# An Exp issued behind the gates in every slot, one reciprocal for both head groups ahead of the second residual half, and GpSimd's division ahead of its retention mixing, in a hybrid decoder layer

**Profiler page.** The page is one execution under the profiler, slowest core; times in us unless marked ns, Lnnn a source line. Parts: engine busy times, 40 slices in busy tenths (PEclk is TensorE's granted clock), DMA queues, the critical chain, the costliest instruction groups (busy, mean ns, idle before and its releaser), DMA issues.

```text
span 299.9 us, 7066 instructions; the slowest of 8 cores (296.1 to 299.9 us)
## 1 busy us (share of the span) xinstructions
PE 265.4 (88%) x1734; PEld 130.2 (43%) x1734; DVE 177.0 (59%) x543; ACT 198.0 (66%) x385; POOL 173.3 (58%) x194
## 2 busy tenths in 40 slices
PE   0766979787798999999999999999999997998975
PEld 0623445434253545454545454545454543344431
DVE  0544555526597575758484847584848485575651
ACT  1936348985857767676767676868566689487730
POOL 2126664434893939393938484857574747767830
PEclk9997989999999999999999999999999999899997
DMA  6999999999999776776797865797461525234521
GB/s 166 280 334 311 301 319 327 242 168 278 293 139 250 200 166 205 142 224 129 200 159 175 182 173 171 159 199 157 124 162 57 161 55 160 59 123 120 150 86 70
DMA packets 62983, 55.30 MB, mean 184 GB/s; under 512 B 44288, under 2 KB 46432, under 8 KB 62944
## 3 DMA queue, kind: packets, MB, share of 16 engines
q1 hardware_dynamic: 61888, 53.80, 68.7%
q0 software_dynamic: 1056, 1.05, 2.3%
HBM read 37.14 MB, written 8.39 MB: 152 GB/s over the span
## 4 chain that ended last, share of the span: by engine, by line
PE 65%; DMA 8%; ACT 7%; issue 7%; DVE 6%; POOL 3%; SPq 1%; POOLq 0%; ACTq 0%; DVEq 0%
PE p_b L471 38%; PE p_b L683 16%; DMA s_xs<-x 5%; DMA s_st<-w_in 3%; POOL s_Pbf L1247 3%; PE p_b L551 3%; PE p_b L483 2%; ACT s_w_in_bf L767 1%; PE p_b L636 1%; ACT s_Pff L866 1%; DVE s_w_out_bf L980 1%; PE p_b L639 1%; PE p_b L588 1%; DVE s_ys L1065 1%; PE p_b L602 1%
## 5 line engine op out<-in xcount | busy, mean ns | idle before, releaser
L471 PE MATMUL p_b<-s_w_in_bf,s_xT 128*128 128x512 bf16 (+1 forms) x688 | 150.2, 365 | 6.6 <-DVE s_xT L985 3.1
L471 PEld LDWEIGHTS p_b<-s_w_in_bf,s_xT 128*128 128x128 bf16 x688 | 63.5, 99 | 68.4 <-issue 15.3
L683 PE MATMUL p_b<-s_w_out_bf,s_mT 128*128 128x512 bf16 x256 | 61.4, 395 | 0.2 <-DMA s_mT<-s_mixed 0.2
L1247 POOL TENSOR_TENSOR s_Pbf<-s_Pff,s_EBc 128x512 bf16<-128x512 f32 x32 | 39.9, 1269 | 24.7 <-ACT s_Pff L866 24.6
L1256 POOL TENSOR_TENSOR s_mixed<-s_ys,s_gates 128x512 bf16<-128x512 f32 x16 | 20.3, 1267 | 44.5 <-ACT s_gates L846 40.3
L866 ACT ACTIVATE s_Pff<-p_b,s_mtmp 128x512 f32<-128x512 f32 x54 | 35.4, 686 | 11.6 <-POOL s_Pbf L1247 11.4
L683 PEld LDWEIGHTS p_b<-s_w_out_bf,s_mT 128*128 128x128 bf16 x256 | 25.3, 101 | 33.0 <-issue 6.6
L1032 DVE TENSOR_TENSOR s_sT<-p_b,s_par 128x256 bf16<-128x256 f32 x32 | 12.1, 419 | 31.9 <-PE p_b L588 31.9
L1095 DVE TENSOR_TENSOR s_xr<-p_b,s_xr 128x512 f32<-128x512 f32 x32 | 22.0, 689 | 14.0 <-PE p_b L683 13.4
L1247 POOL TENSOR_TENSOR s_Pbf<-s_Pff,s_EBp 128x512 bf16<-128x512 f32 x22 | 27.8, 1284 | 0.0
L866 ACT ACT_TABLE_LOAD x11 | 14.1, 1283 | 20.1 <-PE p_b L551 20.0
(11 more groups left out here) (107 smaller groups left out, 376.4 us busy)
## 6 DMA issues: line engine op xcount, KB each, us to landing
s_xs<-x SPq DMA_DIRECT2D x16, 512.0 KB, 5.6
s_xr<-x SPq DMA_DIRECT2D x16, 512.0 KB, 5.8
out<-s_xr SPq DMA_DIRECT2D x32, 256.0 KB, 2.5
s_st<-w_in SPq DMA_DIRECT2D x9, 512.0 KB, 14.0
s_rt<-rope SPq DMA_DIRECT2D x16, 256.0 KB, 6.4
s_xr<-w_in SPq DMA_DIRECT2D x6, 512.0 KB, 15.4
s_w_out_bf<-w_in SPq DMA_DIRECT2D x4, 512.0 KB, 12.2
s_st<-w_out SPq DMA_DIRECT2D x4, 512.0 KB, 10.0
```

What stands on the lines that cost most here:

```text
L471: ins = pe.matmul(out[:, 0:n], xT[t % NXT][:, c, :], w_in_bf[:, c, c0:c0 + n], start=c == 0, stop=c == 7)
L683: ins = pe.matmul(b_out(t)[hf][:, :], mT[t % 2][:, c, :], w_out_bf[:, c, hf * 512:(hf + 1) * 512], start=first and c == chunks[0], stop=la ...
L1247: pool.tensor_tensor(Pbf[2 * g + which][:, :], p_buffer(t, which, g), EB[:, g * 4:(g + 1) * 4, :].rearrange("p h i -> p (h i)"), ALU.mult) ...
```

**Timings so far.**

- median of three runs: 302.16 us
- the profiled execution's own time: 301.48 us
- its span on the slowest core (core 3): 299.9 us
- TensorE matmul busy: 265.4 us (88%)
- ScalarE / VectorE / GpSimd busy: 198.0 / 177.0 / 173.3 us
- L866 table load ahead of the exponentials: x11, 1283 ns each
- L846 table load ahead of the gates: x16, 1283 ns each
- L1247 `weigh_scores`, one product: 1269 to 1284 ns
- L1256 `mix_ret`: x16, 1267 ns each
- L1263 `gate_den`: x32, 612 ns each

**Computes.**

```python
h = rms_norm(x, norm_w)
rq, rk, rv, rg, sq, sk, sv, sg = jnp.split(h @ w_in, offsets, axis=-1)   # 1024 -> 2816
# A) retention, 4 heads, chunks of 128: rotary on rq, rk; decay; state from chunk to chunk
ro = retention(rotary(rq), rotary(rk), rv)
ro = group_norm(ro) * ret_norm_w * silu(rg)
# B) softmax attention over a window of 128, 8 query heads in 2 groups, with a sink
logits = q @ kband.T * 64 ** -0.5 + bias              # q, k RMS-normalised; current and previous block
so = softmax(concat([logits, sink]))[..., :-1] @ vband
so = so * silu(sg)
x = x + concat([ro, so]) @ w_out
```

**Patch.** ScalarE issues a one-column Exp after the gates in every slot before the tail, where before it did so only in slot 11 (and, at another line, in the tail). VectorE adds the sinks for both groups first and takes one reciprocal of eight columns instead of two of four; in slots 1 to 11 this now stands ahead of the second residual half instead of behind it. GpSimd runs `gate_den` for both groups before `mix_ret` in slots 1 to 11, as it did in slot 0; the divisions wait for the one reciprocal.

```diff
@@ act_program
                 if t < TAIL:
                     gate_ret(t)
                     gate_swa(t)
-                if t == TAIL - 1:
+                if t < TAIL:
+
                     act.activation(warm[:, :], eps5[:, :], AF.Exp)
@@ dve_program
-            def denominators(t, g):
-                dve.wait_ge(p_pv, 2 * t + g + 1)
+            def denominators(t):
                 if t == 0:
                     dve.wait_ge(a_es, 1)
-                out = b_pv(t)[g][:, 0:260].rearrange("p (h e) -> p h e", h=4)
                 if t > 1:
                     dve.wait_ge(g_gs, 2 * t - 2)
-                dve.tensor_tensor(den[t % 2][:, g * 4:(g + 1) * 4], out[:, :, 64], esink[:, g * 4:(g + 1) * 4],
-                                  ALU.add).then_inc(v_den, 1)
-                dve.wait_ge(v_den, 2 * t + g + 1)
-                dve.reciprocal(den[t % 2][:, 8 + g * 4:8 + (g + 1) * 4],
-                               den[t % 2][:, g * 4:(g + 1) * 4]).then_inc(v_rec, 1)
+                for g in range(2):
+                    dve.wait_ge(p_pv, 2 * t + g + 1)
+                    out = b_pv(t)[g][:, 0:260].rearrange("p (h e) -> p h e", h=4)
+                    dve.tensor_tensor(den[t % 2][:, g * 4:(g + 1) * 4], out[:, :, 64], esink[:, g * 4:(g + 1) * 4],
+                                      ALU.add).then_inc(v_den, 1)
+                dve.wait_ge(v_den, 2 * t + 2)
+                dve.reciprocal(den[t % 2][:, 8:16], den[t % 2][:, 0:8]).then_inc(v_rec, 1)
@@
                 if 0 < t < TAIL:
                     residual(t - 1, 0)
                     scale_qk(f)
+                denominators(t)
+                if 0 < t < TAIL:
                     residual(t - 1, 1)
-                denominators(t, 0)
-                denominators(t, 1)
@@ pool_program
             def gate_den(t, g):
-                pool.wait_ge(v_rec, 2 * t + g + 1)
+                pool.wait_ge(v_rec, t + 1)
@@
-                if 0 < t < TAIL:
-                    mix_ret(t)
                 gate_den(t, 0)
                 gate_den(t, 1)
-                if t == 0:
+                if t < TAIL:
                     mix_ret(t)
             mix_ret(NT - 1)
```

**Estimate beforehand.** The prediction took TensorE as the bound from about 93 to 245 us. No gain in the steady slots and 0.9 us lost at the hand-over took 302.16 to about 303.0 us; it predicted 302.9 us, range 301.8 to 304.3 us.

**After the run.** Slower: a run takes 0.67% more time than it did.

The changed kernel took 304.44 us (median of 8 executions) where the kernel before took 302.42 us beside it: a ratio of 1.0067 with a 95% interval of 1.0040 to 1.0095. It is slower by about 2.0 us. Run once more on another occasion, it took 302.76 us against 301.33 us, ratio 1.0056 (1.0033 to 1.0078). Some executions run in a slower state, most of them at 320 us and more; the medians, ratios and mean clocks from here on leave them out.

The account below looks back on a forecast made before the run.

Parts of the forecast that it names:

- No gain from the earlier table load: Steady slots, ScalarE: the 1.28 us load moves into idle time, exponentials come about 1.3 us earlier, and the gain vanishes in slack.
- Steady slots keep their length despite the later residual half: Steady slots: the second residual half ends about 0.9 us later, leaving some 0.2 us of slack before TensorE's next scores.
- 0.95 us later weighing and 0.9 us later scores at the hand-over: Slot 11 to the tail: slot 12's weighing starts 0.95 us later, at about 249.05; the scores move back 0.9 us in parallel.
- The sum, 0.9 us or 302.16 to about 303.0 us: Whole kernel: no gain in steady slots, 0.9 us lost at the hand-over, a change well inside 2%.
- The rival on the fast side, a tail that swallows the delay for about 302.0 us: Four tail slots: slack in ScalarE's table loads and the output projections swallows the delay, for about 302.0 us.
- The rival on the slow side, slack missing in eleven slots for about 304.5 us: Steady slots: the 0.2 us of slack isn't there; eleven slots pay 0.1 to 0.2 us each, for about 304.5 us.

**Why the prediction was right in its mechanism and too small in its size.**

**The main cause.** GpSimd's new order in slot 11 makes the loss. The divisions wait there for the reciprocal, the mixing and the weighing of slot 12 stand behind them in the queue, and the attention of slot 12 waits for the weighing. With only GpSimd's order put back the kernel took 299.15 us against 301.43 us of the kernel before (ratio 0.9933); with only VectorE's order put back it stayed slow (302.76 us, ratio 1.0055); with both put back in slot 11 alone it took 301.26 us (ratio 1.0004). So the rest of the change without GpSimd's order is a gain: it splits TensorE's wait of 1.83 us into two of 1.05 and 1.09 us. GpSimd's order delays attention by 0.88 us. The rest of the loss goes with a lower granted clock of TensorE, 0.984 on average over cores and executions against 0.987 and 0.988 in two sets of the kernel before. TensorE's wait ahead of that attention grew from 1.83 to 1.98 us, and on many cores the clock is halved behind it: the next output projection, 3.63 us at the full clock, then takes up to 5.3 us. Filling that wait with eight useless matmuls left the delay as it was, raised the mean clock to 0.990 and took the changed kernel from 302.76 to 300.18 us.

**No gain from the earlier table load: right.** The forecast was that the 1.28 us load moves into idle time of ScalarE and that the chain doesn't pass there. The load moved ahead of the scores; from the retention scores of slot 2 to those of slot 11 both kernels took 137.6 us.

**Steady slots keep their length despite the later residual half: right.** The slack had been put at some 0.2 us. It sufficed: from slot 2 to slot 11 each slot took 15.29 us on the slowest core of both kernels, and with the old order put back in slot 11 alone the kernel was level, at a ratio of 1.0004.

**0.95 us later weighing and 0.9 us later scores at the hand-over: right.** Measured from slot 11's retention scores, the weighing came 0.90 us later (252.75 less 240.22, against 248.10 less 236.47), attention 0.88 us and the scores 0.86 us. That the scores' delay runs in parallel also held: with the residual half early again, attention came not earlier but 0.24 us later than in the changed kernel.

**The sum, 0.9 us or 302.16 to about 303.0 us: this step failed.** It took the delay for the whole price and put TensorE's clock behind the wait at nothing. The measured loss was 2.0 us in one set of runs (ratio 1.0067) and 1.4 us by the medians, 1.7 us by the ratio, in the other (1.0056), where the delay is 0.88 us. In ratios to the kernel before, the terms can be read off four kernels. No delay and no fall of the clock at the hand-over (GpSimd's order put back): 0.9933. Delay and no fall (wait filled): 0.9963. The difference, 0.0030 or 0.9 us, agrees with the delay in the trace. Delay and fall (the changed kernel): 1.0056, so the low clock costs it 0.0093, 2.8 us. No delay and the kernel before's own falls: 1.0000, so 0.0067, 2.0 us, was already being paid. The change therefore adds 0.9 us of delay and 0.8 us of low clock by these medians; the ratios are uncertain by 0.0014 to 0.0029 each, so the second figure is an order of size. The low clock in these sums is more than one fall. A fall at the hand-over costs 1.65 us on the core that has it; the last output projection of the kernel, 3.61 us at the full clock and 5.30 us at the low one, had the low clock on six of eight cores of the kernel before and on seven and six in two profiles of the changed one, but on two with the wait filled and on three with GpSimd's order put back.

**Why the changed kernel pays more for the clock: open in part.** The mean granted clock over all executions was lower in the kernels with the longer wait there. It was 0.992 with a wait of 1.09 us and 0.990 with the wait filled; 0.986 to 0.988 with a wait of 1.82 us (the kernel before in two sets, the Exp alone added, slot 11 put back); 0.984 with 1.98 us (the changed kernel, both sets); and 0.983 with 2.95 us (VectorE's order put back). Single profiles don't show where the changed kernel loses it: the output projection behind the wait had the low clock on five and six of eight cores in its two profiles, and with the wait at 1.82 us on 5, 0 and 5. On the slowest cores of the kernel before and of the changed kernel's second profile, both of which have the fall, slot 12 to slot 13 took 12.92 and 12.96 us; there the changed kernel lost 0.75 us from slot 11 to slot 12 and 0.9 us ahead of its first retention scores. The time is that of the slowest core, so more cores at risk would mean a later end, but that was not tested. The profile before had the hint that the clock has a price here: its chain of waits held 5.25 us for that output projection on the slowest core, against 3.45 us in a steady slot.

**The rival on the fast side, a tail that swallows the delay for about 302.0 us: wrong.** From the retention scores of slot 13 to the end, the slowest cores of both kernels took 38.3 us.

**The rival on the slow side, slack missing in eleven slots for about 304.5 us:** nearly the right time for a wrong reason. From slot 2 to slot 11 no slot paid anything.

**What to carry to other kernels.**

On an engine that takes its work in order, an operation that waits for a late result also holds back what stands behind it: put the part whose inputs are ready ahead, and look at the place where the bound engine is about to wait, not at the steady slots. When a wait of TensorE changes, read the granted clock and the length of the matmuls behind it; the price of a wait can be the wait plus a slower stretch, and its length as one piece may matter more than its sum. Filling such a wait with matmuls that nobody needs is a quick test of which of the two it is.

**What the runs showed of the hardware that was not expected.**

Behind a wait of 1.83 us, so less than 2 us, the granted clock of TensorE fell to half, and it fell after the work had resumed: on the slowest core of the kernel before it was 1.00 in the window 251 to 253 us, in which TensorE was busy for 0.48 of 2.00 us, and 0.50 from 255 to 257 us, in which it was busy throughout. From 259 to 261 us it was 1.00 again. The Trainium skill, TensorE: Matmul & The Clock Gate, section "What's actually happening", has two clocks for the array, 1.2 GHz and 2.4 GHz; the trace agrees, with 0.50 and 1.00 in the windows that lie wholly in either.

With two waits of 1.05 and 1.09 us the clock stayed up on eight of eight cores, while with one of 1.83 us, and 0.20 us ahead of it, it fell on five of eight in the kernel before, and with one of 2.95 us on six of eight. The total idle time is about the same in the first two cases (2.14 and 2.03 us). With the same long wait the clock fell on no core at all in the profile of the kernel before with the Exp alone added, so a single profile doesn't tell what a wait of that length costs. Many executions tell more: the mean granted clock was 0.992 with the two waits of about 1 us, and 0.987 and 0.988 in two sets of the kernel before.
